# Mixture-of-experts loop: one of six weight remainders on GpSimd, the down product by channel tile, the gate's remainder ahead of the next gate

**Trace summary.** How to read it: one execution, slowest core, us unless ns; L and a number is a source line. 1 busy time by engine, 2 the same in 40 slices (tenths; PEclk the granted TensorE clock), 3 DMA queues, 4 the chain that set the end, 5 groups by cost and what they waited for, 6 DMA issues and landing times. The chain is left out here.

```text
span 2838.6 us, 31091 instructions
## 1 busy us (share of the span) xinstructions
PE 2579.1 (91%) x10382; PEld 1683.7 (59%) x10382; DVE 1456.1 (51%) x2345; ACT 1031.0 (36%) x1651; POOL 265.4 (9%) x352
## 2 busy tenths in 40 slices
PE   6798999999679999999969999996899999999968
PEld 4456754458445675444845444354577777777757
DVE  4564212453366431145342227324788888888843
ACT  3201123322220112332230204101387887877740
POOL 0000000220000000022000000000122222222210
PEclk9799999999789999999979997996999999999989
DMA  3330112102234001210221110012699999999945
GB/s 139 115 145 30 38 45 74 60 11 79 74 114 154 32 32 51 69 65 8 82 106 52 67 37 1 0 37 82 239 350 354 354 341 346 353 349 348 363 166 194
DMA packets 83093, 394.23 MB, mean 139 GB/s; under 512 B 18480, under 2 KB 18608, under 8 KB 64688
## 3 DMA queue, kind: packets, MB, share of 16 engines
q1 hardware_dynamic: 63120, 359.29, 34.2%
q0 software_dynamic: 19872, 33.60, 3.1%
HBM read 391.77 MB, written 39.85 MB: 152 GB/s over the span
## 5 line engine op out<-in xcount | busy, mean ns | idle before, releaser
L397 PE MATMUL bank<-hT,ring 128*128 128x512 f32 x1216 | 550.4, 609 | 7.1 <-DMA ring<-in_stream 5.0
L397 PEld LDWEIGHTS bank<-hT,ring 128*128 128x128 f32 x1216 | 234.4, 197 | 288.2 <-issue 285.9
L2438 DVE TENSOR_TENSOR weights_low<-expert_weights,weights_high 128x1024 fp32r<-128x1024 f32 x272 | 320.5, 1219 | 17.8 <-ACT weights_high L2177 17.8
L2177 ACT ACTIVATE weights_high<-expert_weights 128x1024 fp32r<-128x1024 f32 x272 | 273.8, 1060 | 25.0 <-DMA expert_weights<-in_expert_up 19.9
L2085 PE MATMUL ps<-weights_high,xb_parts 128*128 128x512 f32 x544 | 216.6, 398 | 3.1 <-DVE xb_parts L2455 3.1
L2087 PE MATMUL ps<-weights_high,xb_parts 128*128 128x512 f32 x544 | 216.2, 397 | 0.0
L2086 PE MATMUL ps<-weights_low,xb_parts 128*128 128x512 f32 x544 | 216.1, 397 | 0.0
L2444 DVE TENSOR_TENSOR weights_low<-expert_weights,weights_high 128x1024 fp32r<-128x1024 f32 x136 | 166.4, 1225 | 77.4 <-ACT weights_high L2185 77.4
L2185 ACT ACTIVATE weights_high<-expert_weights 128x1024 fp32r<-128x1024 f32 x136 | 143.3, 1056 | 138.5 <-PE ps L2110 138.5
L2108 PE MATMUL ps<-weights_high,gT 128*128 128x512 f32 x272 | 115.3, 424 | 42.2 <-DVE gT L2449 42.2
L1448 PE MATMUL ps<-hT,ring 128*128 128x512 f32 (+1 forms) x352 | 133.1, 535 | 0.0
(11 more groups left out here) (471 smaller groups left out, 4389.3 us busy)
## 6 DMA issues: line engine op xcount, KB each, us to landing
expert_weights<-in_expert_up SPq DMA_DIRECT2D x68, 2048.0 KB, 11.2
ring<-in_stream SPq DMA_DIRECT2D x160, 512.0 KB, 3.5
expert_weights<-in_expert_down SPq DMA_DIRECT2D x68, 1024.0 KB, 6.5
lat<-in_ada SPq DMA_DIRECT2D x48, 512.0 KB, 3.8
expert_weights<-expert_rows SPq DMA_DIRECT2D x8, 2048.0 KB, 19.5
expert_weights<-in_stream SPq DMA_DIRECT2D x6, 512.0 KB, 7.2
arena<-in_const SPq DMA_DIRECT2D x1, 2432.0 KB, 14.8
xT<-in_x SPq DMA_DIRECT2D x2, 1024.0 KB, 6.1
```

The lines of the kernel that those rows point to most:

```text
L397: last = mm(b[:], w[:, k * P:(k + 1) * P], hT[:, k, :], start=(k == 0), stop=(k == KD - 1))
L2177: af(hup[:, cols], wup[:, u % UN, cols], ACT.Copy).then_inc(s["hup_a"], 1)
L2438: v.tensor_tensor(lup[:, u % UN, cols], wup[:, u % UN, cols], hup[:, cols], ALU.subtract).then_inc(s["lup_v"], 1)
```

**Timings so far.**

| | before |
|---|---|
| median of 3 runs | 2832.98 us (2826.9 to 2835.61) |
| the profiled execution, time / span | 2840.43 us / 2838.6 us |
| PE busy | 2579.1 us (91%) |
| DVE busy | 1456.1 us (51%) |
| ACT busy | 1031.0 us (36%) |
| POOL busy | 265.4 us (9%) |
| expert loop, 2200 to 2350 us: PE / DVE / ACT / POOL busy | 142.29 / 130.96 / 121.55 / 39.73 us of 150 |
| the same stretch: granted clock, DMA share | 1.00, 0.93 |

**Computes.**

```python
def body(acc, inp):
    tok, wt, e = inp
    xb = h_pad[tok]
    yb = (jax.nn.silu(xb @ w1[e]) * (xb @ w3[e])) @ w2[e]
    return acc.at[tok].add((yb * wt[:, None].astype(yb.dtype)).astype(acc.dtype)), None

acc0 = jnp.zeros((t + 1, d), h.dtype)
acc, _ = lax.scan(body, acc0, (tok_buf.reshape(n_blk, MOE_BLOCK), w_buf.reshape(n_blk, MOE_BLOCK), blk_exp))
shared = (jax.nn.silu(h @ sw1) * (h @ sw3)) @ sw2
return acc[:t] + shared
```

**Patch.** GpSimd makes the fourth remainder of the up weights (`lup`, columns 3072 to 4095) instead of VectorE, at the start of each of its steps, with a semaphore of its own (`lup_p`). The down product takes channel tile k as its outer loop and the two output halves as its inner one; it waits for the remainder of one tile at a time, ScalarE may refill the high part of a tile when that tile is done, and both halves of y are evicted after the whole product. VectorE makes the gate's remainder (`gt`) ahead of the next block's gate.

```diff
 (TensorE)
                     for k in range(KD):
-                        if k % 2 == 0:
-                            pe.wait_ge(s["lup_v"], i * (4 * UN) + (4 * u + k // 2 + 1))
+                        if k % 2 == 0 and k < 6:
+                            pe.wait_ge(s["lup_v"], i * (3 * UN) + (3 * u + k // 2 + 1))
+                        if k == 6:
+                            pe.wait_ge(s["lup_p"], i * UN + (u + 1))
                         cols = slice(k * 512, (k + 1) * 512)
...
                 def down(i, u):
                     pe.wait_ge(s["gt_v"], i * UN + (u + 1))
-                    pe.wait_ge(s["ldn_v"], i * (2 * UN) + (2 * u + 2))
-                    for half in range(2):
-                        if later(i, u, 1):
-                            pe.wait_ge(s["y_a"], i * (2 * UN) + (2 * u - 1 + half))
-                        for k in range(2):
+                    for k in range(2):
+                        pe.wait_ge(s["ldn_v"], i * (2 * UN) + (2 * u + k + 1))
+                        for half in range(2):
+                            if k == 0 and later(i, u, 1):
+                                pe.wait_ge(s["y_a"], i * (2 * UN) + (2 * u - 1 + half))
 (ScalarE)
                 def hdn_of(i, u, k):
                     if k == 0:
                         act.wait_ge(wdn_in[u % UN], i * 16 + 16 * (u // UN + 1))
-                        if later(i, u, 1):
-                            act.wait_ge(s["dn_mm"], i * (2 * UN) + 2 * u)
+                    if later(i, u, 1):
+                        act.wait_ge(s["dn_mm"], i * (2 * UN) + (2 * u + k - 1))
...
                 def yev(i, u, half):
-                    act.wait_ge(s["dn_mm"], i * (2 * UN) + (2 * u + half + 1))
+                    act.wait_ge(s["dn_mm"], i * (2 * UN) + (2 * u + 2))
 (GpSimd)
+                def lup_of(i, u):
+                    pool.wait_ge(s["hup_a"], i * (4 * UN) + (4 * u + 4))
+                    nc.gpsimd.tensor_tensor(lup[:, u % UN, 3072:4096], wup[:, u % UN, 3072:4096], hup[:, 3072:4096], ALU.subtract
+                                            ).then_inc(s["lup_p"], 1)
+
+                lup_of(0, 0)
+
                 def blocks(i, steps):
                     for u in steps:
+                        lup_of(i, u)
                         gather(i, u + 3)
                         scatter(i, u - 1)
...
+                lup_of(last_i, UN - 1)
                 for b in range(2):
                     pool.wait_ge(gather_in[b], n * 16 + 16)
                 scatter(last_i, UN - 2)
 (VectorE)
                 for o in range(KD):
                     shared_add(o)
-                    if o % 2:
+                    if o % 2 and o < 7:
                         lup_of(0, 0, o // 2)
...
                 def blocks(i, steps):
                     for u in steps:
-                        lup_of(i, u, 3)
                         ldn_of(i, u - 1)
                         lup_of(i, u + 1, 0)
                         lup_of(i, u + 1, 1)
+                        gt(i, u - 1)
                         gate(i, u)
-                        gt(i, u - 1)
                         xt(i, u + 1)
                         lup_of(i, u + 1, 2)
...
-                lup_of(last_i, UN - 1, 3)
                 ldn_of(last_i, UN - 2)
```

More of the change, by code:

```diff
@@ L1929, in experts @@
             "may_gather may_scatter small_in shared_in logit_mm sig_a route_v pos_mm row_mm shup_mm shsil_a shg_v shdn_mm shx_v xb_v "
-            "slot_v near_v slot_mm dst_v table_v tok_p dst_p xt_mm xt_a xt_v up_mm sil_a g_v gt_mm gt_a gt_v dn_mm y_a hup_a lup_v hdn_a ldn_v "
+            "slot_v near_v slot_mm dst_v table_v tok_p dst_p xt_mm xt_a xt_v up_mm sil_a g_v gt_mm gt_a gt_v dn_mm y_a hup_a lup_v lup_p hdn_a ldn_v "
             "acc_mm accx_v fsq_a fsum_v norm_sum norm_sqrt norm_rec norm_row fin_v out_done").split()}
```

**Estimate beforehand.** TensorE was taken to set the end of the expert loop. A loss of 2.65 us less a gain of 0.15, over 66 blocks, gave 165 us on top of 2833: 2998 us, range 2940 to 3060.

**Outcome.** Slower: a run takes 8.2% more time than it did.

| | before | after |
|---|---|---|
| median of 4 runs | 2831.94 us | 3064.62 us (3057.84 to 3068.53) |
| span of the profiled execution | 2838.6 us | 3055.7 us |
| PE / DVE / ACT / POOL busy | 2579.1 / 1456.1 / 1031.0 / 265.4 us | 2661.4 / 1525.8 / 1061.8 / 477.1 us |
| 2200 to 2350 us: clock, DMA share | 1.00, 0.93 | 0.91, 0.74 |

The change made the kernel slower: ratio 1.0816, 95% interval 1.0794 to 1.0838, 232.7 us in all, or 3.53 us for each of the 66 blocks that can stall.

A forecast was written before the change was run, and what follows sets the result against it.

The forecast's parts named there:

- The late remainder: Up product, seventh channel step: GpSimd's remainder, behind the scatter, comes 2.65 us late in every block from the third on.
- The doubt about a GpSimd slowed by VectorE: GpSimd's subtraction, put at 2.6 us: VectorE's traffic might slow it and add to the loss; no size given.
- The granted clock: TensorE's clock might fall in the new gaps and add to the loss; no size, only a range leaning upwards.
- The gate's remainder ahead of the next gate: Wait ahead of the down product: VectorE makes this 0.40 us remainder earlier, gaining 0.15 us a block.
- the down product by channel tile: Down product: first down conversion starts half a product earlier, taking 0.95 us from ScalarE's work ahead of the second y eviction.
- The other side: GpSimd reaches the remainder some 2.7 us earlier, nothing stalls, 0.15 us a block gained: 2823 us; faster given 0.05.

**Why the prediction was right on the cause and short on the size.**

**Main cause.** GpSimd works its list in order, and the change put the weight remainder of block u behind the scatter of block u-2, which waits for that block's second y eviction. TensorE therefore waits some 2.4 us in the up product of each block, and in 46 of the 63 blocks looked at its granted clock falls around that wait, which costs about 1 us more on the mean of all blocks. With the remainder moved ahead of the scatter, still on GpSimd, the kernel took 2816.5 us; as the change has it, 3064.6.

**Direction: right.** Forecast were 2998 us and 0.91 for slower; it was 3064.6 us, 8.2% slower.

**The late remainder: right, mechanism and size.** The forecast had the quarter of the up weights that GpSimd now makes 2.65 us late in each block from the third on: the second eviction 0.95 us earlier than before, the scatter 1.9 us, the subtraction 2.6, the wake-up 0.15. In the trace the seventh channel step is 2.56 us late; the second eviction ends 2.31 us after the up product's start, 0.86 earlier than before (3.17), the scatter ends 1.89 us later, the subtraction takes 2.50, and TensorE starts 0.05 us after it (the 0.15 us for this stood on no row). The doubt about a GpSimd slowed by VectorE cost little: the VectorE subtraction under way had 0.30 us left when GpSimd's began (2411.75 - 2411.45), and it was the next one of VectorE that took 3.36 us. Between the kernel with the remainder back on VectorE (15.0 us faster than before) and the one whose wait was filled with matmuls that nothing reads (165.0 us slower), the difference is 180 us, or 2.73 us a block.

**The granted clock: this is the step that failed.** The forecast named a clock that falls in the new gaps, but put nothing for it into the sum; the range, said to lean upwards for it, reached 62 us above the sum and 58 below. In the trace of one block the clock goes from 1.00 to 0.66 in the 4.3 us after the wait, with matmuls 0.43 us apart; blocks in which it fell last 13.98 us in the median, and those in which it held 12.72. With the wait filled, the clock stayed at 1.00 and 67.7 us of the loss went away, in spite of ten more matmuls a block. That term is about the whole of the miss, 3064.6 - 2998 = 67 us. The rest of the loss, 165.0 us, is what the forecast had summed, and that it meets it so closely is luck: the wait cost 180.0 us where 2.65 x 66 = 175 were forecast, and the gain was 15.0 where 10 were. The clock could have been priced from the profile of before. In the first block of its loop the same matmuls run after waits of 0.89 and 1.57 us with 1.06 us of transposes between them, at a clock of 0.50 from 2033.9 to 2036.6 us and 0.98 from 2036.6 to 2040.6:

```profile
2034.92 0.63 PE L2087 MATMUL ps<-weights_high,xb_parts 128*128 128x512 f32 x1
2035.35 0.63 PE L2085 MATMUL ps<-weights_high,xb_parts 128*128 128x512 f32 x1
...
2037.17 0.39 PE L2087 MATMUL ps<-weights_high,xb_parts 128*128 128x512 f32 x1
2037.40 0.39 PE L2085 MATMUL ps<-weights_high,xb_parts 128*128 128x512 f32 x1
```

They start 0.43 us apart at the lower clock and 0.23 at the higher. Six matmuls of the up product follow the new wait: 6 x 0.20 = 1.2 us a block, an estimate of 79 us if the clock fell in every block, and a price that belonged in the range.

The Trainium skill ("TensorE: Matmul & The Clock Gate", section "Wait — 56ns, not 53.3ns?") gives 426.7 ns between starts of back-to-back 512-column matmuls at 1.2 GHz; the trace agrees, with 0.43 us after the wait. For 2.4 GHz it gives 215.7 ns; here the matmuls start 0.23 us apart at clock 1.00, and the measured number decides.

**The gate's remainder ahead of the next gate, and the down product by channel tile: right in sign, small in size.** The forecast gave the first 0.15 us a block (it took 0.40 us for this subtraction, 0.41 in its row), and the second only the earlier eviction. Without GpSimd's part the wait ahead of the down product fell from 0.56 to 0.32 us, 0.24 us a block, and the kernel gained 15.0 us. How much of that is each of the two was not tried. The tiling also paid in the changed kernel itself: with the down product by halves and the gate's order as before, the second eviction came 0.94 us later in the block, the wait in the up product grew from 2.38 to 3.27 us, and the kernel took 3149.0 us.

**The sum as measured:** 15.0 us gained, 180.0 lost to the wait, 67.7 to the clock after it: 232.7 us over before.

**The other side:** the forecast said that nothing would stall, and 2823 us come out, if GpSimd got to the remainder some 2.7 us earlier. With that order the kernel took 2816.5 us.

**What to carry to other kernels.**

Before moving work to an idle engine, read its list, not its busy share: GpSimd was busy 9% of the span, but in order, and the new work stood behind a wait for something that came late in the same block. Put such work ahead of the wait it doesn't need. And price a new wait of TensorE twice, once as idle time and once as the slower matmuls behind it: here 2.4 us of waiting cost another 1.0 on the mean.

**What the runs showed of the hardware.**

- Waits of 2.4 us brought the clock down in 46 of 63 blocks, not in all, and waits of 0.56 us before left it at 1.00. With waits of 3.3 us the clock in the loop was 0.86 to 0.90. The length of the wait alone does not decide: in one of the 17 blocks in which the clock held, TensorE had waited 3.52 us. What does was not tried.
- Subtractions of VectorE and GpSimd that both read two operands from SBUF hold each other up. VectorE's took 1.22 us alone; beside a GpSimd subtraction that ran from 2411.45 to 2413.95 the second of a pair took 3.36 us and ended at 2415.02, 1.07 us after it. GpSimd's took 2.50 us when the VectorE subtraction under way had 0.30 us left at its start, and 3.32 when it had 1.06 left (2410.66 - 2409.60, with the remainder ahead of the scatter). A GpSimd copy of one column, 0.36 us before, took 1.18 beside VectorE.
- The Trainium skill ("SBUF — State Buffer", section "SBUF: two separate sides") says that the two engines share a pair of ports as an exclusive lock: whichever starts first has it for the whole instruction, and the other blocks. The trace agrees: VectorE's subtraction ended 1.07 us after GpSimd's, and GpSimd's was 0.82 us longer where VectorE's had 0.76 us more to run. In the kernel with the remainder ahead of the scatter this cost no time, but VectorE was then busy 142.81 of 150 us.
